# A decoder trunk on eight cores: two more weight slots in layer 0, and adaptive tiles moved from the down projection to earlier stages

## The edit

Layer 0's planes H are read up to ZV's last block and written again by the norm behind O. Their room now holds two weight slots for the blocks in between: each slot has a first block and a last block for which it may be taken. A block takes, among the slots open to it, the one whose last use is oldest. The dots at ZV go from 11 to 12, at U from 4 to 6, at PA from 10 to 11, at PB from 6 to 8; O has 4 in another order; D has 6 (2 at each of three output blocks) in place of 12 (4 at each).

```diff
-ADA_DOTS = {"ZV": (2, 3, 3, 3), "U": (1,) * 4, "Q": (1,) * 4, "GA": (3,) * 4, "GB": (3,) * 4, "PA": (3, 2, 3, 2),
-            "PB": (1, 2, 1, 2), "O": (1,) * 4, "UP": (0, 1) * 5 + (0,)}
-ADA_DOTS_DOWN = (2, 1, 1)
+ADA_DOTS = {"ZV": (3,) * 4, "U": (1, 2, 1, 2), "Q": (1,) * 4, "GA": (3,) * 4, "GB": (3,) * 4, "PA": (3, 3, 3, 2),
+            "PB": (2,) * 4, "O": (2, 1, 1, 0), "UP": (0, 1) * 5 + (0,)}
+ADA_DOTS_DOWN = (1, 1, 0)
...
-    w_at, slot_from, ada_slots = [], [], []
+    w_at, slot_from, slot_to, ada_slots = [], [], [], []
     for n in range(RING):
         w_at.append(o[0])
         slot_from.append(None)
+        slot_to.append(len(blocks))
         o[0] += block_bytes
...
-    for offset, end, after in ((h_at + 2 * y_bytes, h_at + 4 * DT * 2 * NI[0], first_b[(0, "UP", FT // 2 - 1)]),
-                               (mixers_free, ln_at, last_down),
-                               (wh_at, wh_at + SPLIT * block_bytes, pieces[-1]),
-                               (ada_at, ada_at + 4 * ADA_RING * D, tiles[-1] - LO_AHEAD)):
+    for offset, end, after, to in (
+            (h_at, h_at + 4 * DT * 2 * NI[0], first_b[(0, "ZV", 3)], first_b[(0, "O", 3)] + 1),
+            (h_at + 2 * y_bytes, h_at + 4 * DT * 2 * NI[0], first_b[(0, "UP", FT // 2 - 1)], len(blocks)),
+            (mixers_free, ln_at, last_down, len(blocks)),
+            (wh_at, wh_at + SPLIT * block_bytes, pieces[-1], len(blocks)),
+            (ada_at, ada_at + 4 * ADA_RING * D, tiles[-1] - LO_AHEAD, len(blocks))):
...
             slot_from.append(after)
+            slot_to.append(to)
             offset += block_bytes
...
-        slot = min((n for n, a in enumerate(slot_from) if a is None or a < b), key=lambda n: -1 if slot_from[n] is None else slot_from[n])
+        slot = min((n for n, a in enumerate(slot_from) if (a is None or a < b) and b < slot_to[n]), key=lambda n: -1 if slot_from[n] is None else slot_from[n])
```

## The computation

```python
for l in range(2):
    mod = silu(c) @ ada_w[l] + ada_b[l]                 # 6 groups of 1024
    sh1, sc1, g1, sh2, sc2, g2 = split(mod, 6)
    h = rms_norm(x, norm1_w[l]) * (1 + sc1) + sh1
    q, k, v, z, gates = split(h @ w_in[l])              # z = U and ZV, gates = GA and GB
    y_attn = sliding_window_attention(rope(q), rope(k), v, sinks[l])
    y_sgu = spatial_gating(gelu(z), ...)
    merged = sigmoid(gate_a) * (y_sgu @ proj_a[l]) + sigmoid(gate_b) * (y_attn @ proj_b[l])
    x = x + g1 * (merged @ w_out[l])                    # PA, PB, then O
    h2 = rms_norm(x, norm2_w[l]) * (1 + sc2) + sh2
    x = x + g2 * conv_ffn(h2, ...)                      # G, UP (1024 x 2816 each), then D
return rms_norm(x, final_norm_w)
```

## Baseline

| what | value |
|---|---|
| median of 3 runs | 669.16 us (666.83 to 741.87) |
| the profiled execution | 666.2 us, span 664.4 us |
| spans of the 8 cores | 654.8 to 664.4 us |
| TensorE busy (PE) | 594.0 us, 89% |
| VectorE busy (DVE) | 398.0 us, 60% |
| ScalarE busy (ACT) | 218.4 us, 33% |
| moved by DMA | 197.56 MB, mean 297 GB/s |
| chain that ended last | PE 80%, DMA 8%, DVE 4%, SyncE's queue 4% |
| weight loads | 129 of 1024 KB, 12.8 us to landing (median) |
| adaptive tiles | 96 of 512 KB, 13.6 us to landing (median) |

### Profiler output for the unedited kernel

One profiled execution on the slowest core, in us unless ns is written; L12 is line 12 of the kernel. 1 busy time (PEld: TensorE's weight loads), 2 busy tenths in 40 slices (PEclk: granted clock), 3 DMA queues, 4 the chain that ended last, 5 costly groups with the idle time before them and its releaser, 6 DMA issues.

```text
span 664.4 us, 13165 instructions; the slowest of 8 cores (654.8 to 664.4 us)
## 1 busy us (share of the span) xinstructions
PE 594.0 (89%) x5526; PEld 547.9 (82%) x5526; DVE 398.0 (60%) x887; ACT 218.4 (33%) x463; POOL 15.4 (2%) x30
## 2 busy tenths in 40 slices
PE   0409999999999999889999989987999999989996
PEld 0209999988889999789999989876998899967773
DVE  0788946787767655788988869873354421241212
ACT  1338113123323100367676555412122321032212
POOL 0000001012000000000000000000000100000000
PEclk9959999999999999979999989997999999989999
DMA  8998999987699999927787999999999999999970
GB/s 192 345 343 299 338 293 343 322 299 255 225 300 343 342 332 325 348 82 259 245 265 246 229 337 343 328 335 343 342 343 322 327 345 315 339 324 339 340 287 17
DMA packets 36251, 197.56 MB, mean 297 GB/s; under 512 B 5088, under 2 KB 5728, under 8 KB 19296
## 3 DMA queue, kind: packets, MB, share of 16 engines
q1 hardware_dynamic: 35760, 196.16, 88.8%
q10 hardware_dynamic: 432, 0.55, 0.7%
HBM read 196.43 MB, written 0.26 MB: 296 GB/s over the span
## 4 chain that ended last, share of the span: by engine, by line
PE 80%; DMA 8%; DVE 4%; SPq 4%; issue 2%; ACT 1%; DVEq 0%; ACTq 0%
PE PS L721 40%; PE PS L701 14%; PE PS L702 6%; DMA WS<-weights 5%; SPq L562 3%; DMA ADA<-ada 3%; PE PS L739 3%; PE PS L755 3%; PE PS L647 3%; PE PS L844 2%; PE PS L845 2%; PE PS L846 2%; PE PS L674 2%; PE PS L857 2%; PE PS L658 1%
## 5 line engine op out<-in xcount | busy, mean ns | idle before, releaser
L721 PEld LDWEIGHTS PS<-HF,WS 128*64 128x64 f32 (+1 forms) x2164 | 183.6, 163 | 21.1 <-issue 17.6
L721 PE MATMUL PS<-HF,WS 128*64 128x66 f32 (+3 forms) x2164 | 192.7, 266 | 5.0 <-ACT HF L954 3.1
L1127 DVE CUSTOM_DVE_ANT_0 ADA<-ADA,COND 128x1024 f32<-128x1024 f32 x80 | 95.6, 1220 | 30.3 <-DMA ADA<-ada 30.1
L701 PE MATMUL PS<-H,WH 128*128 128x392 f32 x352 | 105.1, 369 | 4.3 <-DVE H L1186 4.3
L702 PE MATMUL PS<-H,WL 128*128 128x196 f32 x352 | 90.1, 256 | 0.0
L1115 DVE TENSOR_TENSOR WL<-WS,WH 128x2048 fp32r<-128x2048 f32 (+1 forms) x39 | 86.8, 2229 | 1.5 <-ACT WH L905 1.4
L905 ACT ACTIVATE WH<-WS 128x2048 fp32r<-128x2048 f32 (+1 forms) x39 | 72.3, 1867 | 41.8 <-DMA WS<-weights 41.8
L701 PEld LDWEIGHTS PS<-H,WH 128*128 128x128 f32 x352 | 67.7, 192 | 4.5 <-issue 4.5
L702 PEld LDWEIGHTS PS<-H,WL 128*128 128x128 f32 x352 | 68.8, 196 | 0.0
L701 PE MATMUL PS<-FF,WH 128*128 128x388 f32 x176 | 53.2, 371 | 7.0 <-DVE WL L1115 4.1
L1367 DVE SCALAR_TENSOR_TENSOR CV<-PS,COL,CV 128x194 f32<-128x194 f32 (+1 forms) x88 | 24.8, 345 | 50.5 <-ACT CV L997 50.5
(11 more groups left out here) (156 smaller groups left out, 714.1 us busy)
## 6 DMA issues: line engine op xcount, KB each, us to landing
WS<-weights SPq DMA_DIRECT2D x129, 1024.0 KB, 12.8
ADA<-ada SPq DMA_DIRECT2D x96, 512.0 KB, 13.6
WS<-weights SPq DMA_DIRECT2D x4, 768.0 KB, 14.6
LN<-ln SPq DMA_DIRECT2D x2, 1024.0 KB, 15.8
X<-x SPq DMA_DIRECT2D x1, 1296.0 KB, 17.5
MIXW<-mixw SPq DMA_DIRECT2D x2, 512.0 KB, 15.5
MIXB<-mixb SPq DMA_DIRECT2D x1, 784.0 KB, 11.9
CST<-consts SPq DMA_DIRECT2D x1, 768.0 KB, 27.8
```

Source lines behind the costliest of these rows:

```text
L701: mm(dst, WH[:, w, k, wc], x2, start=done + k == 0, stop=False)
L721: ins = mm(PS[p0:p0 + width, 2 * u.slot + j, 0:n], WS[w_slot[b]][:, k, c:c + width], src[:, done + k, c0:c0 + n], start=done + k == 0, sto ...
L1127: v.tensor_tensor_reduce(tile, tile, COND[:], 1.0, 0.0, ALU.mult, ALU.add, accum_out=ADA_SUM[:, n:n + 1]).then_inc(ada_sum, 1)
```

## Expected

TensorE was taken to bound most of the kernel, with gains only at layer 0's two seams, the second norm (1.5 and about 1 us) and the down projection (4.5 us): about 7 us off some 668, so 661.5 us, between 655 and 668.5.

## On the chip

Change in run time: +1.2%.

The changed kernel takes 675.3 us (median of 10 runs, 674.39 to 677.35), the kernel before 667.22 us (10 runs, lowest 665.34). The ratio is 1.0123, with a 95% interval of 1.0109 to 1.0138: about 8 us slower. Comparisons use only executions in which no group of four cores ran at a lower granted clock than the other; the slots alone had two of these (667.35 and 670.97 us), too few for a ratio, and one later kernel had none, so both are read by the stages of their profiled cores.

A forecast was written before the change was run, and what follows sets the result against it.

The forecast's parts named there:

- its terms, 1.5, 1 and 4.5 us off 668: Second norm: 1.5 us from running ahead, about 1 us from the dot behind O's last block; down projection: 4.5 us.
- Seven slots run ahead of five, so loads come earlier: From U to O seven slots run ahead instead of five; G's first loads no longer wait for the last PB block.
- The load queue has room, as it is 0.88 busy from 126 to 232 us: Before the second norm, about 13 us of 106 are free; the moved tiles fill some 9 us of them.
- The second norm gains 2.5 us: First seam of layer 0: 1.5 us from two blocks more ahead, about 1 us from O's dot.
- The 1.5 us put on earlier weights: At the second norm, two blocks more ahead give 6 us, against 4.6 us for three tiles at PA and PB.
- The load of 12.25 us: Weight load by which the chain enters the second norm, after the last PB block freed its slot; ScalarE queues behind it.
- The down projection gains 4.5 us: Second seam of layer 0: six tiles less are 9 us less traffic, so most of 7 us of waits go.
- the 4.1 us of waits for split weights: At the down projection, TensorE's wait for split weights, part of the 7 us that should mostly go.
- The wait of 2.9 us with no named cause: At the down projection, TensorE's other wait, part of the same 7 us that should mostly go.
- The way to the other side: Tiles late at U, PA, PB; second norm some 5 us later, down projection keeps its waits: 672 us; no own chance.

The follow-up runs named there:

- one later kernel: Whole change, but dots at ZV and U as before and three tiles back at the down projection; first six times (median 691.02 us) not comparable, again 667.94 us, ratio 1.0009.

## Review

### Why the prediction was wrong

The forecast was 661.5 us, 7 us faster (its terms, 1.5, 1 and 4.5 us off 668, give 661.0); measured was 675.3 us, 8 us slower. The main cause is that the new weight slots moved the loads of the adaptive tiles in the order of issue, behind weight blocks and behind a wait, in the same stage where the change doubled the dots (VectorE's products of a tile with the condition) on half of U's blocks. With the tiles' loads put back at the places that five slots gave them, and slots, dots and bytes as changed, the kernel took 667.91 us, a ratio of 1.0008 to the kernel before in place of 1.0123. So the order of issue costs about 1.15% of 667 us, 7.7 us (5 to 10 us by the intervals of the two ratios), nearly all of the loss. That edit also put five tile loads of the down projection further ahead, a stage that changed by 0.4 us.

- **Seven slots run ahead of five, so loads come earlier, and the sum has no term for a load that comes later: this step failed.** It is true of the weights: G's first load went out 10.4 us ahead of O's first matmul, against 0.2 us behind it before. It is not true of the tiles. One engine issues all loads in one order, and the tile loads' places are computed from the slots; more slots put weights ahead of tiles. The diff shows none of this; the loop that places the tiles and the slots' table together do. The tiles of U's second block went out at 95.93 us in place of 87.03 us. VectorE takes its instructions in order; the dot stood 14.08 us for its tile where it had stood 7.28 us, later dots waited too, and the rotated query behind them came 10 us later than before. TensorE waited 7.3 us for it, and the stage from U to the first attention scores went from 31.84 to 38.50 us (medians of the cores). The stage behind it, to PA, lost another 2.0 us. Both were as before, 31.84 and 84.89 us, with the loads back in place.
- **The load queue has room, as it is 0.88 busy from 126 to 232 us: this step failed too, as a measure of what the moved tiles cost.** Room counted over 106 us says nothing of the place where the queue is full. From 94 to 126 us it was 0.98 busy already (in the row, 0.98 is the share, behind the clock), and there the first tiles of the change fall:

```profile
94.00:126.00 32.00, 32.00 (x194) 31.88 (x193) 18.99 (x34) 7.06 (x11) 3.27 (x4) 1.00 0.98 327
```

The six tiles moved without the slots kept the stage from U at 31.86 us in the median (34.7 us on the slowest core), and lengthened the norm stage from 28.08 to 32.48 us.
- **Neither part does it alone.** The slots alone kept the stage from U at 32.14 us, although their dot stood 10.96 us; the tiles alone kept it at 31.86 us, at a ratio of 1.0006. The slots with only the tiles at PA and PB took 32.66 us there (ratio 1.0009), and with only the tiles at ZV and U 37.58 us (ratio 1.0040).
- **The second norm gains 2.5 us: failed.** The stage from O to G went from 28.08 to 31.15 us. The 1.5 us put on earlier weights were too much: the slots alone brought the weights 10.4 us ahead and left the stage at 28.08 us, 0.4 us less than before on two cores and the same on the others. The load of 12.25 us stood on the chain, but hardly anything was to be had from it. In the changed kernel it did leave the chain, but tile loads of 17 us took its place, with PB's results behind their dots, and TensorE waited 2.9 us at O for them. With the loads put back the stage took longer, 32.78 us, with a weight load of 20.67 us on the chain. The tiles at PA and PB with O's new order of dots are what cost here: without them the stage took 28.16 us. Which of the two, and how the late weights and the late tiles share it, was not tried.
- **The down projection gains 4.5 us: right in cause and size.** D to layer 1's first block went from 63.00 to 58.14 us, and the 4.1 us of waits for split weights went away. The tiles alone gave 58.66 us, the slots alone 62.74 us. The wait of 2.9 us with no named cause stayed at 2.6, so the parts were not quite those of the forecast. Half of the tiles give nearly all of it: with nine of twelve left there the stage took 58.51 us.
- **The way to the other side** was named with its mechanism, late tiles at U, PA and PB with VectorE standing at their dots. It was put at the norm, with 672 us, where the larger part lies at U; and it was taken to come with the down projection's waits staying, which they did not.

With the order put right, the change is worth nothing that these runs can tell from zero: the 4.7 us that the norm stage loses and the 5.2 us that the down projection gains cancel.

The Trainium skill, "PSUM — Partial Sum Buffer", section "Engine vs sequencer instructions", says that the queues of ScalarE, VectorE and GpSimdE are strict FIFO. The trace agrees: nothing of VectorE's passed the dot in its 14.08 us. The Trainium skill, "DMA: Bandwidth & Descriptors", section "Two DMAs through the same engine are not ordered", says that within one queue of one DMA engine descriptors start in order. The traces agree, as far as they show it: a tile issued at 95.93 us, behind two weight blocks, had its dot at 112.48 us, and one issued at 87.75 us, ahead of them, at 103.79 us.

### What to carry to other kernels

Before adding buffers to one of several streams that share an issuing engine, write out the order of issue with and without them, and look for small loads that fall behind large ones, above all where an in-order engine waits for the small ones. Room in a queue has to be read in the stage where the added bytes fall, and a margin that one change uses up without harm (a dot that stood 10.96 us and cost TensorE 0.3 us) is missing for the next. A long load on the chain is not yet a gain: here issuing it 10 us earlier was worth 0.4 us at most. Bytes taken from one seam and put ahead of another are a trade; sum both seams before counting the gain.

### What the runs showed of the hardware that was not expected

The cores differ in pairs. In the changed kernel one core of each pair (0 and 1, 2 and 3, and so on) is 10 to 15 us behind the other:

```profile
core 0: 671.5 us, clock 0.961
core 1: 661.2 us, clock 0.964
core 2: 675.6 us, clock 0.958
core 3: 660.3 us, clock 0.968
core 4: 660.2 us, clock 0.964
core 5: 672.3 us, clock 0.961
core 6: 670.9 us, clock 0.966
core 7: 659.8 us, clock 0.964
```

The cores are listed from the trace of the changed kernel with span and clock. In each pair the one behind is the one whose first block also started later (core 2 at 49.54 us and core 3 at 47.53 us, for one); in the kernel before, the gaps are 3.7 to 9.3 us, by the same rule. The metric is the slowest core, so it pays for the worse side of each pair: on the slowest core of the profile the differences of the stages add up to 9 us, in the medians of the cores to some 5 us, and the ratio gives 8 us. The Trainium skill, "HBM Reference", section "Specifications (TRN2)", says that the two cores of a domain share its bandwidth. The spans do not speak against that, but no run here had one core of a pair idle, so the reason for the uneven halves stays open.
